# One phase in place of three before the attention, and the squares of four head groups added by VectorE

### Which function is being tuned?

```python
kv_blocks = compress_kv(kvc_all, cmp_pos, cmp_w1, cmp_w2)   # (rows + pos) @ w1 -> silu -> @ w2, per block of 32
o_cmp, p_cmp = compressed_attention(q_a, kv_blocks, qpos)
...
o_nsa = (gate_a[:, :, 0] * o_cmp + gate_a[:, :, 1] * o_slc + gate_a[:, :, 2] * o_win)
...
mix = jnp.concatenate([rms_norm(o_nsa, norm_nsa_out), o_hg], axis=-1)
h = h + mix @ w_out
```

### What does the change do?

`weigh_positions`, `compress_prompt` and `prepare_attention` become one phase. The rows are no longer read back from HBM: TensorE picks and transposes them from `kv_a` by 64 products with a strided view of the identity, whose outputs are the four banks that the transposes of the halves wrote. The weights arrive by `c` (keys, values) and not by `l`; the position sums of one `c` run as one chain of 16 operations that each wait for the one before, `c` 0 and then `c` 1, where the two alternated. The first 16 pages are split at the end of this phase, so the attention's first products wait for nothing, and its loads of the next 16 start without a wait. In the mix, VectorE adds the four groups' squares, and 8 products (16 instructions) sum them over partitions in place of 32 (64 instructions); they stand after `t == 13` in place of 5, and the spreading of the factors after `t == 15` in place of 12.

```diff
         @block.sync
         def _(sp):
+            sp.dma_start(m.pos[:], m.dram["cmp_pos"]).then_inc(pos_in, 16)
+            for c in range(2):
+                for l in range(2):
+                    sp.dma_start(m.w1[c][:, l], m.dram["cmp_w1"][:, c, l]).then_inc(w1_in[c], 16)
+            sp.dma_start(m.table[:], m.dram["page_table"]).then_inc(table_in, 16)
             sp.dma_start(m.dram["gated"], m.gate_b[:]).then_inc(gate_saved, 16)
+            for target, source in ((m.w2_k, "cmp_w2_k"), (m.w2_v, "cmp_w2_v")):
+                sp.dma_start(target[:], m.dram[source]).then_inc(w2_in, 16)
+            sp.wait_ge(table_in, 16)
+            sp.wait_ge(m.rows_stored, 8 * 16)
+            sp.wait_ge(turned, 4)
             for q in range(QUADS):
                 load_raw(sp, m, q)
+            for target, source in zip(m.masks, ("causal_add", "window_add", "near_add", "cmp_keep")):
+                sp.dma_start(target[:], m.dram[source]).then_inc(masks_in, 16)
+            sp.wait_ge(masks_in, 16 * len(m.masks))
             sp.wait_ge(gate_saved, 16)
 
         @block.tensor
         def _(pe):
-            for c in range(2):
-                for k in range(KVH):
-                    for s in range(PAIRS):
-                        last = nc.tensor.transpose(m.bank[2 * c + k][:, s * n_half:(s + 1) * n_half],
-                                                   m.row_halves[:, 2 * c + k, 2 * s:2 * s + 2].rearrange("n s d -> n (s d)"),
-                                                   m.identity[0:n_half, 0:n_half])
-                    last.then_inc(turned, 1)
-            pe.wait_ge(rows_kept, 4)
+            for a in range(2 * KVH):
+                out = m.bank[a][:].rearrange("p (s n) -> p s n", s=PAIRS)
+                for i in range(QT):
+                    for j in range(2):
+                        last = nc.tensor.matmul(out[j * HEAD:(j + 1) * HEAD, :, i * 8:(i + 1) * 8],
+                                                m.kv_a[:, i, a * HEAD:(a + 1) * HEAD],
+                                                m.identity[:].rearrange("t (n s j) -> t j s n", s=PAIRS, j=2)[:, j],
+                                                start=True, stop=True)
+                last.then_inc(turned, 1)
             for u in range(UNITS):
                 c, f = u // 2, u % 2
+                if not f:
+                    pe.wait_ge(rows_kept, 2 * (c + 1))
+                    pe.wait_ge(w1_in[c], 2 * 16)
                 for l in range(2):
                     for s in range(PAIRS):
-                        last = nc.tensor.matmul(m.bank[u][:, l * 256:l * 256 + width],
+                        last = nc.tensor.matmul(product_bank[u][:, l * 256:l * 256 + width],
                                                 m.w1[c][:, l, s, f * P:(f + 1) * P], rows[:, s, c],
                                                 start=s == 0, stop=s == PAIRS - 1)
                 last.then_inc(product_done, 1)
+            for c in range(2):
+                pe.wait_ge(weighted, 2 * PAIRS * (c + 1))
+                for f in range(2):
+                    last = nc.tensor.matmul(m.bank[6 + c][:, f:f + 1], position[:, c, f * P:(f + 1) * P],
+                                            m.mean_weights[:, 0:1], start=True, stop=True)
+                last.then_inc(bias_done, 1)
...
+            def weigh_position(c):
+
+                dve.wait_ge(w1_in[c], 2 * 16)
+                for n in range(2 * PAIRS):
+                    l, s = n // PAIRS, n % PAIRS
+                    w1, pos = m.w1[c][:, l, s], m.pos[:, c, l, s:s + 1]
+                    if n == 0:
+                        last = nc.vector.tensor_scalar(position[:, c], w1, pos, None, ALU.mult)
+                    else:
+                        dve.wait_ge(weighted, 2 * PAIRS * c + n)
+                        last = nc.vector.scalar_tensor_tensor(out=position[:, c], in0=w1, scalar=pos,
+                                                              in1=position[:, c], op0=ALU.mult, op1=ALU.add)
+                    last.then_inc(weighted, 1)
+
+            def scale_bias(c):
+                dve.wait_ge(bias_done, c + 1)
+                nc.vector.tensor_scalar(m.hidden_bias[:, 2 * c:2 * c + 2], m.bank[6 + c][:, 0:2], float(DM), None,
+                                        ALU.mult).then_inc(bias_ready, 1)
+
+            def half_sum(u):
+                dve.wait_ge(high_kept, u + 1)
+                nc.vector.tensor_tensor(before[:, u % 2],
+                                        product_bank[u][:, 0:width].rearrange("p (k n) -> p k n", k=KVH),
+                                        high[:, :, 1:n_half + 1], ALU.add).then_inc(sum_ready, 1)
+
             nc.vector.memset(high[:], 0.0).then_inc(zeroed, 1)
             nc.vector.memset(m.kc_prompt[:], 0.0).then_inc(zeroed, 1)
             nc.vector.memset(m.vc_prompt[:], 0.0).then_inc(zeroed, 1)
-            for c in range(2):
-                for k in range(KVH):
-                    dve.wait_ge(turned, 2 * c + k + 1)
-                    nc.vector.tensor_copy(rows[:, :, c, k],
-                                          m.bank[2 * c + k][:].rearrange("p (s n) -> p s n", s=PAIRS)).then_inc(rows_kept, 1)
-            for u in range(UNITS):
-                dve.wait_ge(high_kept, u + 1)
-                nc.vector.tensor_tensor(before[:, u % 2], m.bank[u][:, 0:width].rearrange("p (k n) -> p k n", k=KVH),
-                                        high[:, :, 1:n_half + 1], ALU.add).then_inc(sum_ready, 1)
-            dve.wait_ge(product_done, UNITS)
-            for l in range(2):
+            for a in range(2 * KVH):
+                dve.wait_ge(turned, a + 1)
+                nc.vector.tensor_copy(rows[:, :, a // 2, a % 2],
+                                      m.bank[a][:].rearrange("p (s n) -> p s n", s=PAIRS)).then_inc(rows_kept, 1)
+            dve.wait_ge(pos_in, 16)
+            weigh_position(0)
+            weigh_position(1)
+            half_sum(0)
+            half_sum(1)
+            scale_bias(0)
+            for l in (1, 0):
                 dve.wait_ge(weights_high, l + 1)
                 nc.vector.tensor_tensor(m.w1_low[0][:, l], m.w1[0][:, l], m.w1_high[0][:, l].bitcast(F32), ALU.subtract)
+                if l:
+                    half_sum(2)
+                    half_sum(3)
+                    scale_bias(1)
+            dve.wait_ge(gate_saved, 16)
+            for i in range(QUADS):
+                dve.wait_ge(chunk_high, i + 1)
+                nc.vector.tensor_tensor(chunk_of(m.rows_low, i), m.raw[i], chunk_of(m.rows_high, i).bitcast(F32),
+                                        ALU.subtract)
...
             act.wait_ge(zeroed, 3)
-            for c in range(2):
+            nc.scalar.activation(m.gates[:], m.kv_b[:, 0:QT, 256:280], ACT.Sigmoid)
+
+            def weight_high(c):
+                act.wait_ge(w1_in[c], 2 * 16)
                 for l in range(2):
                     nc.scalar.activation(m.w1_high[c][:, l], m.w1[c][:, l], ACT.Copy).then_inc(weights_high, 1)
-            for u in range(UNITS):
+
+            def keep_high(u):
                 act.wait_ge(product_done, u + 1)
-                part = m.bank[u][:, 256:256 + width].rearrange("p (k n) -> p k n", k=KVH)
+                if u:
+                    act.wait_ge(sum_ready, u)
+                part = product_bank[u][:, 256:256 + width].rearrange("p (k n) -> p k n", k=KVH)
                 nc.scalar.activation(high[:, :, 0:n_half], part, ACT.Copy).then_inc(high_kept, 1)
+
+            def silu(u):
                 act.wait_ge(sum_ready, u + 1)
+                act.wait_ge(bias_ready, u // 2 + 1)
                 nc.scalar.activation(hidden[:, u // 2, u % 2], before[:, u % 2], ACT.Silu,
                                      bias=m.hidden_bias[:, u:u + 1]).then_inc(hidden_ready, 1)
+
+            weight_high(0)
+            weight_high(1)
+            keep_high(0)
+            keep_high(1)
+            silu(0)
+            silu(1)
+            keep_high(2)
+            keep_high(3)
+            for q in range(QUADS):
+                act.wait_ge(m.page_in[q], 16 * CHUNK)
+                nc.scalar.activation(chunk_of(m.rows_high, q), m.raw[q], ACT.Copy).then_inc(chunk_high, 1)
+            silu(2)
+            silu(3)
...
             for i in range(QUADS, QUADS * STEPS):
-                sp.wait_ge(chunk_split, i - QUADS + 1)
+                if i >= 2 * QUADS:
+                    sp.wait_ge(chunk_split, i - 2 * QUADS + 1)
...
                     if h < STEPS:
-                        pe.wait_ge(chunk_split, QUADS * (h + 1))
+                        if h:
+                            pe.wait_ge(chunk_split, QUADS * h)
...
-            for i in range(QUADS):
-                split_high(i)
...
             def sum_squares():
 
+                pe.wait_ge(squares_folded, GQA - 1)
                 for i in range(QT):
-                    for g in range(GQA):
-                        pe.wait_ge(prompt_squared, g + 1)
```

(106 more changed lines are left out.)

1 line of the change is left out of this document (added).

### What did one profiled run look like?

How to read it: one execution, slowest core, us unless ns; L and a number is a source line. 1 busy time by engine, 2 the same in 40 slices (tenths; PEclk the granted TensorE clock), 3 DMA queues, 4 the chain that set the end, 5 groups by cost and what they waited for, 6 DMA issues and landing times. The chain is left out here.

```text
span 2191.0 us, 36693 instructions
## 1 busy us (share of the span) xinstructions
PE 1981.4 (90%) x13849; PEld 1807.9 (83%) x13849; DVE 986.8 (45%) x2156; ACT 684.6 (31%) x1466; POOL 50.4 (2%) x89
## 2 busy tenths in 40 slices
PE   3997999895799999998878999999999999999885
PEld 3985878774678888885558999999999999999885
DVE  6213753334455555555645443332333223336545
ACT  4211511311445445454523333310112101214442
POOL 2000000000000000000000000000000000000000
PEclk9998999997899999999978999999999999999998
DMA  3110012325211112203353111111111111111112
GB/s 120 38 39 20 0 49 67 96 90 158 73 47 43 40 54 84 59 20 85 103 192 117 38 48 48 48 39 48 48 47 44 43 48 48 38 39 41 55 45 80
DMA packets 117239, 133.70 MB, mean 61 GB/s; under 512 B 16297, under 2 KB 97218, under 8 KB 116042
## 3 DMA queue, kind: packets, MB, share of 16 engines
q1 hardware_dynamic: 107722, 124.42, 18.1%
q10 hardware_dynamic: 9408, 7.88, 1.1%
HBM read 120.91 MB, written 15.53 MB: 62 GB/s over the span
## 5 line engine op out<-in xcount | busy, mean ns | idle before, releaser
L326 PE MATMUL banks<-normed_high,dense_high 128*128 128x344 f32 x1248 | 400.6, 321 | 13.9 <-DVE ple_result L2394 11.2
L327 PE MATMUL banks<-normed_low,dense_high 128*128 128x344 f32 x1248 | 398.6, 319 | 0.0
L328 PE MATMUL banks<-normed_high,dense_low 128*128 128x344 f32 x1248 | 398.6, 319 | 0.0
L308 ACT ACTIVATE dense_high<-dense_raw 128x1024 fp32r<-128x1024 f32 (+2 forms) x91 | 89.2, 981 | 524.2 <-PE banks L328 493.7
L326 PEld LDWEIGHTS banks<-normed_high,dense_high 128*128 128x128 f32 x1248 | 234.5, 188 | 16.9 <-DVE ple_result L2394 13.2
L326 PE MATMUL banks<-xn_high,dense_high 128*128 128x344 f32 x720 | 233.4, 324 | 11.5 <-DVEq L312 11.5
L327 PEld LDWEIGHTS banks<-normed_low,dense_high 128*128 128x128 f32 x1248 | 234.4, 188 | 0.2
L328 PEld LDWEIGHTS banks<-normed_high,dense_low 128*128 128x128 f32 x1248 | 234.6, 188 | 0.0
L327 PE MATMUL banks<-xn_low,dense_high 128*128 128x344 f32 x720 | 232.1, 322 | 0.0
L328 PE MATMUL banks<-xn_high,dense_low 128*128 128x344 f32 x720 | 232.0, 322 | 0.0
L1353 PE MATMUL banks<-cache_high,compress_w_high 128*128 128x256 f32 x512 | 152.6, 298 | 12.6 <-DVE cache_low L1606 12.6
(11 more groups left out here) (365 smaller groups left out, 3557.5 us busy)
## 6 DMA issues: line engine op xcount, KB each, us to landing
dense_raw<-in_w_gate_up SPq DMA_DIRECT2D x44, 512.0 KB, 3.8
kv_a<-in_cache_cmp SPq DMA_DIRECT2D x256, 64.0 KB, 1.8
key_slot<-in_slc_k SPq DMA_DIRECT2D x128, 64.0 KB, 1.9
dense_raw<-in_w_down SPq DMA_DIRECT2D x16, 512.0 KB, 3.5
value_slot<-in_slc_v SPq DMA_DIRECT2D x80, 64.0 KB, 1.8
x_chunk<-in_x SPq DMA_DIRECT2D x8, 516.0 KB, 3.7
h<-in_x SPq DMA_DIRECT2D x1, 4128.0 KB, 13.7
out_y<-result SPq DMA_DIRECT2D x8, 516.0 KB, 3.0
```

What stands on the lines that cost most here:

```text
L308: self.nc.scalar.activation(self.high[:, s, 0:n], self.raw[:, s, 0:n], ACT.Copy).then_inc(self.high_ready[s], 1)
L326: self.nc.tensor.matmul(out, self.high[:, s, k], high[:, k, cols(g)], start=k == 0, stop=False)
L327: self.nc.tensor.matmul(out, self.high[:, s, k], low[:, k, cols(g)], start=False, stop=False)
L328: last = self.nc.tensor.matmul(out, self.low[:, s, k], high[:, k, cols(g)], start=False, stop=k == n - 1)
```

### How fast was the old version?

| what | us |
|---|---|
| median of 3 runs | 2195.67 |
| lowest and highest | 2191.34, 2197.66 |
| profiled execution, its own time | 2192.83 |
| profiled execution, its span | 2191.0 |

### Did it help?

Change in run time: -1.7%.

The kernel takes 2157.28 us (median of 4 runs, 2153.42 to 2161.89) against 2194.19 us; the ratio is 0.9833, 95% interval 0.9817 to 0.9849, so 36.9 us less. The profiled execution took 2157.19 us with a span of 2155.4.

A forecast was written before the change was run, and what follows sets the result against it. No engine was seen as full: three phases run one after another, each held by a chain of another engine. The front's 21 us and the mix's 9 sum to 30: 2195.7 - 30 = 2165.7, so 2166 us, 8 in 10 between 2157 and 2177.

The forecast's parts named there:

- the reading back of the halves: Front: listed with two phase ends and the first pages' split behind the masks as what goes; no size of its own.
- Term one: Front's start: TensorE turns the rows in 128 instructions, at most 16 us, estimated 10, leaving VectorE free near 530.
- the slow strided turning: Front: strided turning far slower than a plain product, delaying position chain and page loads; 2203 us, slower given 0.01.
- Term two: Front, VectorE: 32 position sums, each waiting for the last, take 16 to 17 us and end near 547.
- Term three: Front's end: half sums and low parts of weights and pages, about 10 us of VectorE; attention begins near 557.
- Term four: Mix: three VectorE adds overlap the squares, 16 instructions follow; scaling and all behind 6.5 to 9 us sooner, likeliest 9.

### Why was the prediction right, and where its terms were too small?

The prediction was 2166 us; measured were 2157.28, just inside the lower edge of its range of 2157 to 2177. It saw the mechanism, the position sums beside the products and a shorter sum of squares, and sized the gain at 30 us where it was 36.9.

**The main cause.** The position sums and the products of the first layer now run side by side. 23.5 of the 35.6 us between the two profiled spans lie in the front, the stretch from the end of the key and value projection to the attention (58.2 to 34.7 us). The largest part is that the position sums on VectorE (12.5 us before, 16.2 in their new form) and the 16 us of the first layer's products on TensorE, one behind the other in two phases before, now run from 527.6 to 543.8 at the same time. With one wait added, so that the products stand behind the sums again, the kernel took 2176.24 us, 16.5 us more by the ratios (0.9908 against 0.9833). By the two traces the 23.5 us add up so. The products begin 9.3 us after the front's first load where it was 27.7, 18.4 sooner: 12.5 of position sums, 2.4 of the products that make the bias of them and of the phase's end, and 4.4 of turning and copying, which now fit into the wait for the weights, less 0.9 because the weights landed later. Behind the products 5.1 more were won (9.2 us in place of 14.4). The masks account for these: with their loads in a phase of their own again, 5.9 us more stood between the first half sum and the attention. The kernel's time shows less of them, 2161.53 us or 2.2 us more by the ratios, with intervals that overlap, so what they are worth to the whole kernel is not settled. The other part of the gain, about 10.8 us and outside the front, is the sum of squares: with the old sum of squares put back, in its old place among the products, the kernel took 2170.58 us, and the stretch of the values and the mix was 10.8 us longer.

**The read-back is a condition and not a cost.** The prediction listed the reading back of the halves among what the change takes away. Taken out of the kernel before by itself, it was worth about 3 us (ratio 0.9988, interval 0.9978 to 0.9997), since it lay beside the position sums, which held that phase anyway. Put back into the merged phase it cost 27 us by the ratios (2184.80 us), 22 of them in the front: the rows arrived 26.9 us into the phase, and as VectorE copies them ahead of the position sums, both strands started 21 to 22 us late. They still lay beside each other. So the turning from `kv_a` is what lets both strands start early, and the two parts of the change are not to be added up one by one. The 5 us left are in the attention, whose code is the same, and stay unexplained.

**Term one, turning the rows: mis-sized.** It was put at 10 us, with VectorE free near 530. It took 7.30 us for 128 instructions, 0.057 each, less than half of the 0.126 of an instruction with 128 columns on either side, so the slow strided turning that the prediction feared did not come. With the copies, VectorE was through with it 8.1 us into the phase. What then held the phase was something that the prediction did not price: the weights landed 9.3 us in, and both engines started with them. That this is close to the 10 us predicted is luck.

**Term two, the chain of position sums: right.** Predicted were 16 to 17 us; it was 16.2 (527.56 to 543.8), 0.519 us from one to the next where the alternating form had 0.40. The Trainium skill (VectorE: DVE Perf Modes, "The DRAIN you can't avoid") says that an operation which is not held starts before the pipeline is empty, and also that a semaphore behind each of eight copies cost nothing. The traces agree with the first: with a wait only on the last but one the step was 0.40 us, shorter than the operation's 475 ns. They do not bear out the second for this operation: with a wait on the one just before, the step is 0.519 us (7.78/15), longer than its 485 ns, and here the measurement decides. The waits cost 32 times 0.12, some 4 us of chain; without them the products, which end at the same moment, would hold the phase, so by this estimate little would be won.

**Term three, the tail: nearly right.** About 10 us were predicted behind the chain, 9.2 came. Together the front came out 2.6 us shorter than predicted: 37.3 predicted (519.7 to 557), 34.7 measured.

**Term four, the mix: mis-sized by the clock.** For the sum of squares the prediction put three adds on VectorE and 16 instructions behind them, and the scaling 9 us sooner. The three adds ended where they were put, 5.9 us after the first product of the values. The 16 instructions were priced at the 0.206 us of the old row and took 0.122 each (1.95/16): 1.3 us were won there. The old row ran at a granted clock of 0.53, nearly all of it at 1.2 GHz, and the new one at 1.00, 2.4 GHz. The sum was done 8.0 us sooner (7.9 us after the first product of the values, where it was 15.9). Another 2.2 us came behind it: the products that spread the factors began 0.2 us after the reciprocal and not 2.5. So the scaling began 10.2 us sooner and not 9.

**What is left.** 1.4 us of the difference between the two profiled executions lie ahead of every changed line, and 0.4 in the attention; the medians differ by 1.3 us more than the spans. Of the 6.9 us by which the gain was put too small (30 against 36.9), 2.5 are the front and 1.2 the mix; the other 3 are these, are in no term of the sum, and belong to the scatter of single executions as far as the traces tell. The median of the kernel before, 2195.67 when the prediction was made, is 2194.19 with one run more. The attention and the dense part kept their lengths, as was said (552.0 to 551.5 and 1022.1 to 1022.1).

**What stays open.** In the run with the masks apart the products took 1.6 us less than in the changed kernel, and the work behind both strands still began with the end of the position sums; in the run with the old sum of squares the weights landed 1.2 us sooner, and the front was shorter by as much. So the weights' landing and the position chain hold the merged phase, with the products close behind. How much two shorter chains of position sums would give was not tried. Nor was it measured what the split of the first pages at the end of the merged phase is worth by itself: from the end of the products to the attention's first product it is 9.2 us now and was 14.4, and the 5.9 us of the masks' phase leave nothing of that difference for it.

### What carries over to other kernels?

When two phases are each held by another engine, the overlap that merging them gives is worth at most the shorter of the two strands, here 12.5 us, and it is to be had only if the inputs of both are there early; look first at which input lands last, since a load that costs nothing where it is may be the one that both strands wait for. What else stood between the strands goes with it, here 6.8 us of bias, phase end and turning. One part has no single price: the read-back was worth 3 us taken away alone and 27 us put back. Price instructions that move behind a longer wait or into another mix of work by rows at both clock levels, and price a sum of many small products (one column each) by the count of its instructions and the clock: 64 took 13.8 us at 0.50, 0.216 each, and 16 took 2.0 us at 1.00, 0.122 each.

### What did the runs show of the hardware?

**Small pieces keep the DMA engines busy at less than half of the rate.** In the kernel before, in two stretches of the first phase, first while the weights move and then with only the halves (pieces of 64 floats, 256 bytes):

```profile
524.00:533.00 9.00, 0.00 (x0) 0.00 (x0) 4.94 (x14) 0.00 (x0) 0.00 (x0) 0.50 1.00 414
534.00:539.00 5.00, 0.00 (x0) 0.00 (x0) 5.00 (x14) 0.00 (x0) 0.00 (x0) 0.50 1.36 158
```

The last two columns are the busy share and GB/s: busy all the time in both (the share adds up the packets' times, and passes 1 where they overlap), 414 GB/s and then 158. With the read-back in the merged phase the halves moved at 156 GB/s from 540 to 543. No run changed the size of the pieces alone, so that the size is the reason is not shown. The packets under 512 bytes fell from 16297 to 12137 with the read-back gone. The Trainium skill (DMA: Bandwidth & Descriptors, "Specifications") asks for 512 bytes and more for line rate; the halves' 256 bytes lie under it and these rows agree.

**The clock falls in other places from one execution to another.** The kernels with the masks apart and with the merged read-back had an attention of 556.3 us where the others had 551.5 to 552.7, in code that is the same. In ten microseconds late in the attention, at the same distance from its start, first the changed kernel and then the one with the masks apart:

```profile
1023.00:1033.00 10.00, 7.69 (x66) 4.41 (x66) 6.49 (x21) 6.11 (x18) 0.91 (x2) 1.00 0.38 105
```

```profile
1028.40:1038.40 10.00, 8.73 (x70) 5.07 (x68) 4.67 (x17) 4.23 (x17) 0.91 (x2) 0.83 0.35 101
```

TensorE is 77 and 87% busy, with pauses between its products, and is granted 1.00 in the one and 0.83 in the other, so part of it ran at 1.2 GHz. Both kernels with the longer attention lose clock in this part, and each left one profiled execution, so it is not shown whether chance or the edit ahead of it moves the place. Chance of that size there is: four executions of the changed kernel lie between 2153.42 and 2161.89 us. A difference of 3 to 5 us in such a stretch can therefore not be put down to the edit on the strength of one trace; it is why the experiments above are judged by the stretch that the edit touches and by the repeated times together.
